# Sixteen normed tiles turned on TensorE, and twelve of w_out's given six buffers

## The edit

The sixteen tiles of ffn1's norm are no longer turned by DMA. TensorE multiplies each 128x128 block by an identity into PSUM banks 4 to 7, and ScalarE copies the 128x1024 result into HT. Tiles 0 to 3 are flipped before piece 0, tiles 4 to 7 inside it, tiles 8 to 11 behind piece 1's second chunk and 12 to 15 behind piece 2's. The identity goes first on GpSimd's queue; x's tiles are loaded four ahead instead of three; the gain is loaded right after tile 0; SyncE's loads of positions and of the next gain no longer stand behind the transposes. In w_out, tiles 32 to 43 rotate over six buffers, three of them at the place of ffn1's silu scratch, and of ffn2's weights load 1 starts behind tile 12 and loads 2 to 5 at w_out's end.

```diff
-        self.XN = [self.bf("AR", 6144 + i * 2048, [128, 1024]) for i in range(3)]
+        self.XN = [self.bf("AR", (6144, 8192, 10240, 0, 2048, 4096)[i], [128, 1024]) for i in range(6)]
+        self.ident = self.bf("AR", 30464, [128, 128])
...
+FLIPS = 16
+def xn_place(n):
+    if n < 32:
+        return n % 3
+    return (n - 32) % 6 if n < 44 else (n - 44) % 3
...
     def scale(self, e, t, gain):
...
-        if n >= 3:
-            e.wait_ge(k.sem(f"n_ht{n % 3}"), 16 * (n // 3))
+        earlier = [m for m in range(n) if xn_place(m) == xn_place(n)]
+        if earlier:
+            self.read(e, earlier[-1])
...
+    def flip(self, e, t):
+        k = self.k
+        e.wait_ge(k.sem("n_xn"), t + 1)
+        if t == 0:
+            e.wait_ge(k.sem("n_id"), 16)
+        if t >= 2:
+            e.wait_ge(k.sem("n_fe"), t - 1)
+        for j in range(8):
+            ins = e.matmul(k.pp[2 + t % 2][:, j * 128:(j + 1) * 128], k.XN[xn_place(t)][:, j * 128:(j + 1) * 128], k.ident,
+                           start=j % 4 == 0, stop=j % 4 == 3)
+        ins.then_inc(k.sem("n_fp"), 1)
+
+    def flipped(self, e, t):
+        k = self.k
+        e.wait_ge(k.sem("n_fp"), t + 1)
+        e.activation(k.HT[:, :, t * 128:(t + 1) * 128], k.pp[2 + t % 2].rearrange("p (a b) -> p a b", a=8), AF.Copy
+                     ).then_inc(k.sem("n_fe"), 1)
...
     def pe(self, e):
...
+            if self.i == 0 and p == 0:
+                for t in range(4):
+                    self.before.flip(e, t)
...
                 self.first(e, p, c)
                 if c == 0 and p > 0:
                     self.second(e, p - 1)
+                if self.i == 0 and p == 0:
+                    for t in (4 + 2 * c, 5 + 2 * c):
+                        self.before.flip(e, t)
+                if self.i == 0 and p in (1, 2) and c == 1:
+                    e.wait_ge(self.k.sem("f_x"), 8 * p)
+                    for t in range(4 + 4 * p, 8 + 4 * p):
+                        self.before.flip(e, t)
...
     def act(self, e):
         if self.i == 0:
-            for t in range(8):
+            for t in range(7):
                 self.square_x(e, t)
+                if 0 < t < 4:
+                    self.before.flipped(e, t - 1)
+                if t == 3:
+                    self.before.flipped(e, 3)
...
+                if self.i == 0 and p == 0:
+                    self.before.flipped(e, 4 + 2 * c)
+                    if c == 0:
+                        self.square_x(e, 7)
+                    self.before.flipped(e, 5 + 2 * c)
+                if self.i == 0 and p < 3 and (p, c) not in ((0, 0), (2, 1)):
+                    self.square_x(e, 6 + 4 * p + 2 * c)
+                    self.square_x(e, 7 + 4 * p + 2 * c)
+                if self.i == 0 and p in (1, 2) and c == 1:
+                    for t in range(4 + 4 * p, 8 + 4 * p):
+                        self.before.flipped(e, t)
...
     def pool(self, e):                      # Ffn
...
+            e.dma_start(out=k.ident, in_=k.dr["ident"]).then_inc(k.sem("n_id"), 16)
             self.load(e, 0)
...
     def pool(self, e):                      # WOut
...
-            if t in (3, 8, 12):
-                ffn.loads.start(e, (3, 8, 12).index(t) + 1)
+            if t == 12:
+                ffn.loads.start(e, 1)
         e.wait_ge(k.sem("wo_p"), 32)
-        for n in (4, 5):
+        for n in range(2, 6):
             ffn.loads.start(e, n)
```

More of the change, by code:

```diff
@@ L143, in _prep_consts @@
     c["rdec"] = cc.reshape(128, 32).astype(np.float32)
+    c["ident"] = np.eye(128, dtype=np.float32)
     c["g512"] = [float(g ** 512) for g in gam]
@@ L264, in load @@
         k = self.k
-        e.dma_start(out=k.X[:, t, :], in_=k.dr["x"][t * 128:(t + 1) * 128, :]).then_inc(k.sem(f"c_x{t}"), 16)
+        e.dma_start(out=k.X[:, t, :], in_=k.dr["x"][t * 128:(t + 1) * 128, :]).then_inc(k.sem(f"c_x{t % 8}"), 16)
     def sp(self, e):
         k = self.k
-        for t in range(4):
+        self.load(e, 0)
+        e.dma_start(out=k.gain, in_=k.dr["g_ffn1"]).then_inc(k.sem("n_gain0"), 16)
+        for t in range(1, 4):
             self.load(e, t)
-        e.dma_start(out=k.gain, in_=k.dr["g_ffn1"]).then_inc(k.sem("n_gain0"), 16)
         e.dma_start(out=self.LAM, in_=k.dr["lam"]).then_inc(k.sem("c_lam"), 16)
@@ L321, in factor, with read @@
         e.tensor_tensor(k.rs[:, n:n + 1], k.rs[:, n:n + 1], k.half[:, 0:1], ALU.pow).then_inc(k.sem("n_rs"), 1)
+    def read(self, e, n):
+        if n < FLIPS:
+            e.wait_ge(self.k.sem("n_fp"), n + 1)
+        else:
+            b = xn_place(n)
+            e.wait_ge(self.k.sem(f"n_ht{b}"), 16 * sum(1 for m in range(FLIPS, n + 1) if xn_place(m) == b))
     def scale(self, e, t, gain):
@@ L327, in scale @@
             e.wait_ge(k.sem(f"n_gain{self.i}"), 16)
-        if n >= 3:
-            e.wait_ge(k.sem(f"n_ht{n % 3}"), 16 * (n // 3))
-        e.scalar_tensor_tensor(k.XN[n % 3], k.X[:, t, :], k.rs[:, n:n + 1], gain, ALU.mult, ALU.mult
+        earlier = [m for m in range(n) if xn_place(m) == xn_place(n)]
+        if earlier:
+            self.read(e, earlier[-1])
+        e.scalar_tensor_tensor(k.XN[xn_place(n)], k.X[:, t, :], k.rs[:, n:n + 1], gain, ALU.mult, ALU.mult
                                ).then_inc(k.sem("n_xn"), 1)
@@ L335, in turn @@
         e.wait_ge(k.sem("n_xn"), n + 1)
-        e.dma_start_transpose(out=k.HT[:, :, t * 128:(t + 1) * 128], in_=k.XN[n % 3]).then_inc(k.sem(f"n_ht{n % 3}"), 16)
+        e.dma_start_transpose(out=k.HT[:, :, t * 128:(t + 1) * 128], in_=k.XN[xn_place(n)]
+                              ).then_inc(k.sem(f"n_ht{xn_place(n)}"), 16)
+    def flip(self, e, t):
[14 more added lines that the diff above has]
+                     ).then_inc(k.sem("n_fe"), 1)
     def ready(self, e, t):
         n = self.i * NT + t
-        e.wait_ge(self.k.sem(f"n_ht{n % 3}"), 16 * (n // 3 + 1))
+        if n < FLIPS:
+            e.wait_ge(self.k.sem("n_fe"), n + 1)
+        else:
+            self.read(e, n)
     def last(self, e, t, gain, out):
@@ L483, in second @@
         e.wait_ge(k.sem("f_at"), self.unit(p, nch - 1) + 1)
+        if self.i == 0 and p < 3:
+            e.wait_ge(k.sem("n_fe"), 8 + 4 * p)
         for j in range(8):
@@ L521, in square_x @@
     def square_x(self, e, t):
-        e.wait_ge(self.k.sem(f"c_x{t}"), 16)
-        if t > 0 and t + 3 < NT:
-            self.consts.load(e, t + 3)
+        e.wait_ge(self.k.sem(f"c_x{t % 8}"), 16 * (t // 8 + 1))
+        if t + 4 < NT:
+            self.consts.load(e, t + 4)
         self.before.square(e, t)
@@ L528, in act @@
         if self.i == 0:
-            for t in range(8):
+            for t in range(7):
                 self.square_x(e, t)
+                if 0 < t < 4:
+                    self.before.flipped(e, t - 1)
+                if t == 3:
+                    self.before.flipped(e, 3)
+        else:
+            for n in range(41, 44):
+                self.before.read(e, n)
         for p, (g, tb) in enumerate(self.pieces):
@@ L533, in act @@
                 self.silu(e, p, c)
-                if self.i == 0 and g == 0 and tb < 2:
-                    self.square_x(e, 8 + tb * 4 + 2 * c)
-                    self.square_x(e, 9 + tb * 4 + 2 * c)
+                if self.i == 0 and p == 0:
[9 more added lines that the diff above has]
+                        self.before.flipped(e, t)
                 if self.i == 0 and p == 3 and c == 1:
@@ L567, in dve @@
         if self.i == 0:
-            for t in range(8):
+            for t in range(6):
                 self.before.scale(e, t, k.gain)
@@ L575, in dve @@
                         self.add(e, p - 1, j)
-                if self.i == 0 and g == 0 and tb < 2:
-                    self.before.scale(e, 8 + tb * 4 + 2 * c, k.gain)
-                    self.before.scale(e, 9 + tb * 4 + 2 * c, k.gain)
+                if self.i == 0 and p < 3 and (p, c) != (2, 1):
+                    self.before.scale(e, 6 + 4 * p + 2 * c, k.gain)
+                    self.before.scale(e, 7 + 4 * p + 2 * c, k.gain)
                 if self.i == 0 and p == 3 and c == 1:
@@ L632, in sp @@
         if self.i == 0:
-            for t in range(NT):
-                self.before.turn(e, t)
             self.tables.sp(e)
@@ L2076 @@
     shared["ret_inv"] = C["ret_inv"]
+    shared["ident"] = C["ident"]
     shared["rope_inv"] = C["rope_inv"]
```

## The computation

```python
def _rms(x, w=None):
    y = x * lax.rsqrt(jnp.mean(x * x, axis=-1, keepdims=True) + EPS)
    return y * w if w is not None else y

def _swiglu(h, wg, wu, wd):
    return (jax.nn.silu(h @ wg) * (h @ wu)) @ wd

# x is (8, 2048, 1024) f32; D_FF is 2816
x = x + 0.5 * _swiglu(_rms(x, ffn1_norm), ffn1_w_gate, ffn1_w_up, ffn1_w_down)
h = _rms(x, mix_norm)
...                                   # h @ w_in, three mixing branches, gates -> merged
x = x + merged @ w_out
x = x + 0.5 * _swiglu(_rms(x, ffn2_norm), ffn2_w_gate, ffn2_w_up, ffn2_w_down)
x = _rms(x, final_norm)
```

## Where the time went without the edit

| what | value |
|---|---|
| median of 3 runs (lowest to highest) | 2519.93 us (2519.07 to 2525.76) |
| the profiled execution's own time, and the span of its slowest core | 2522.82 us, 2520.7 us |
| busy share of the span: PE, DVE, ACT, POOL | 91%, 48%, 35%, 23% |
| first matmul of ffn1 (L464); start of the unbroken run of its products after the stops (L464) | 46.84 us; 102.40 us |
| first matmul of w_out (L1940), of ffn2 (L464) | 1971.46 us, 2050.01 us |
| first weights of ffn1 (`ffn_gu`) issued | 1.84 us |
| first x tile squared; fourth x tile squared | 7.06 us; 13.46 us |
| one eviction by ACT of 128x1024 f32 from PSUM to bf16 (L1254) | 906 ns |
| one weight load 128x128, busy; steady step of eight 128x512 matmuls | 98 ns; 1.73 us |

### Its profile

The page is one execution under the profiler, slowest core; times in us unless marked ns, Lnnn a source line. Parts: engine busy times, 40 slices in busy tenths (PEclk is TensorE's granted clock), DMA queues, the critical chain, the costliest instruction groups (busy, mean ns, idle before and its releaser), DMA issues.

```text
span 2520.7 us, 39125 instructions; the slowest of 8 cores (2497.5 to 2520.7 us)
## 1 busy us (share of the span) xinstructions
PE 2291.4 (91%) x12622; PEld 1112.3 (44%) x12848; DVE 1197.4 (48%) x2103; ACT 873.7 (35%) x1524; POOL 587.0 (23%) x926
## 2 busy tenths in 40 slices
PE   1799999999999998998888887797999889999998
PEld 0244444444444443554554554554444334444443
DVE  2464334466565662333666666454221444343346
ACT  2111111245555552223666666855112121111113
POOL 2000000121111111442565555231343210000002
PEclk9899999999999999998999999998999989999999
DMA  9813321582452524223131113677113792320303
GB/s 204 141 17 51 51 33 18 109 168 45 70 78 34 76 43 66 39 43 61 27 52 25 27 27 66 90 124 134 26 26 46 135 154 34 51 38 14 51 1 134
DMA packets 281252, 165.39 MB, mean 66 GB/s; under 512 B 196448, under 2 KB 271584, under 8 KB 280928
## 3 DMA queue, kind: packets, MB, share of 16 engines
q0 software_dynamic: 76032, 76.55, 20.3%
q1 hardware_dynamic: 201424, 73.22, 15.1%
q10 hardware_dynamic: 3600, 13.11, 2.1%
HBM read 175.42 MB, written 16.78 MB: 76 GB/s over the span
## 4 chain that ended last, share of the span: by engine, by line
PE 75%; DMA 7%; DVE 5%; issue 4%; ACT 3%; POOL 2%; DVEq 2%; SPq 1%; ACTq 0%; POOLq 0%
PE pp L464 12%; PE pp L489 12%; PE pp L472 12%; PE pp L701 8%; PE pp L1828 4%; PE pp L942 4%; DMA sb_HT<-sb_AR 4%; PE pp L697 4%; PE pp L1167 3%; PE pp L1218 2%; PE pp L1848 2%; PE pp L1850 2%; ACT sb_W L1254 2%; PE pp L926 2%; PE pp L1523 1%
## 5 line engine op out<-in xcount | busy, mean ns | idle before, releaser
L464 PE MATMUL pp<-sb_HT,sb_W 128*128 128x512 bf16 x1383 | 335.2, 383 | 63.5 <-DMA sb_HT<-sb_AR 61.3
L515 ACT ACTIVATE sb_AR<-pp 128x512 f32<-128x512 f32 x176 | 105.1, 597 | 792.7 <-PE pp L464 775.4
L472 PE MATMUL pp<-sb_HT,sb_W 128*128 128x512 bf16 x1379 | 332.6, 381 | 3.0 <-DVE sb_X L1958 1.5
L489 PE MATMUL pp<-sb_W,sb_MT 128*128 128x512 bf16 x1378 | 314.9, 380 | 11.8 <-DVE sb_X L557 8.1
L551 DVE TENSOR_TENSOR sb_MT<-sb_AR,pp 128x512 bf16<-128x512 f32 x176 | 120.9, 687 | 402.1 <-PE pp L472 391.4
L1254 ACT ACTIVATE sb_W<-pp 128x1024 bf16<-128x1024 f32 (+1 forms) x320 | 265.6, 906 | 56.8 <-PE pp L1196 38.1
L557 DVE SCALAR_TENSOR_TENSOR sb_X<-pp,sb_X 128x512 f32<-128x512 f32 x384 | 259.3, 689 | 53.3 <-PE pp L489 52.9
L464 PEld LDWEIGHTS pp<-sb_HT,sb_W 128*128 128x128 bf16 x1408 | 138.4, 98 | 231.8 <-issue 68.8
L701 PE MATMUL pp<-sb_W,sb_HT 128*128 128x512 bf16 x1003 | 229.4, 379 | 1.1
L489 PEld LDWEIGHTS pp<-sb_W,sb_MT 128*128 128x128 bf16 x1408 | 136.1, 98 | 183.2 <-issue 25.0
L472 PEld LDWEIGHTS pp<-sb_HT,sb_W 128*128 128x128 bf16 x1408 | 138.5, 98 | 171.0 <-issue 7.5
(11 more groups left out here) (169 smaller groups left out, 3008.7 us busy)
## 6 DMA issues: line engine op xcount, KB each, us to landing
sb_W<-out POOLq DMA_DIRECT2D x16, 768.0 KB, 7.3
sb_W<-ffn_g POOLq DMA_DIRECT2D x10, 1024.0 KB, 11.0
sb_W<-ffn_u POOLq DMA_DIRECT2D x10, 1024.0 KB, 13.9
sb_W<-ffn_d POOLq DMA_DIRECT2D x10, 1024.0 KB, 9.2
xs<-sb_X SPq DMA_DIRECT2D x16, 512.0 KB, 4.1
y<-sb_MT SPq DMA_DIRECT2D x16, 512.0 KB, 2.7
sb_AR<-xs ACTq DMA_DIRECT2D x13, 512.0 KB, 9.1
sb_X<-x ACTq DMA_DIRECT2D x12, 512.0 KB, 10.0
```

Of the source, the lines that this page charges most:

```text
L464: ins = e.matmul(ps[u % 2], wg[:, kk, c * 128:(c + 1) * 128], k.HT[:, kk, tb * 512:(tb + 1) * 512], start=kk == 0, stop=kk == 7)
L472: ins = e.matmul(ps[2 + u % 2], wu[:, kk, c * 128:(c + 1) * 128], k.HT[:, kk, tb * 512:(tb + 1) * 512], start=kk == 0, stop=kk == 7)
L489: ins = e.matmul(ps[4 + o % 4], self.AT[p % 2][:, c, j // 2 * 128:(j // 2 + 1) * 128], wd[:, c, j % 2 * 512:(j % 2 + 1) * 512], start=c == ...
```

## Timing with the edit

The edit saved 0.83% of the run time.

The kernel after takes 2503.7 us (median; 2494.0 to 2505.8 us) against 2520.8 us: ratio 0.9917, interval 0.9889 to 0.9945. That is 17 us where 37 were forecast, and 4.7 us above the top of the range. These two medians count every execution; their ranges, and all medians, ranges and means further down, leave out those in which one die ran at a lowered clock (without them the two are 2503.3 and 2520.4 us). The profiled execution took 2503.69 us.

What follows compares the result with a forecast made beforehand. The prediction took TensorE as the busiest engine, held up by late turned tiles at the start and in w_out, where the DMA engines are full. 2520 less 20 (start) and 17 (w_out) gave 2483 us, range 2466 to 2499.

Steps and rivals of the forecast that it cites:

- the start: From kernel start through ffn1: first product moves from 46.8 to 30 us, 17 us, plus 3 us taken back; 20 us saved.
- the first weights: At the start: their load, issued at 1.84 us and landing 28.0 us later, ends last and sets the first product.
- the stops behind it: In the 55.6 us after the first product: of 31 us lost there, most stays and 3 us come back.
- the twelve flips behind the first four: Behind the first product: at least 0.8 us each by the weight loads, putting 10 us on TensorE.
- waits for ScalarE's copies: At the ends of pieces 0, 1 and 2: evictions of 906 ns behind two squares each stop TensorE some 12 us.
- 17 us for the kernel: In w_out: six buffers remove 16.8 us of stops, the slow clock gives a few back, postponed weights may cost some; 17 us.
- the two stops of TensorE: In w_out: VectorE's scale waits for a buffer a transpose still reads, stopping TensorE twice, 16.8 us; six buffers remove both.
- the postponed weights: At w_out's end: 4 MB compete with the last transposes and may hold pieces 2 and 3 of ffn2 for some us.

## Looking back

### Why the prediction was wrong: the start as forecast, w_out's saving not on the slowest core

**Main cause.** The metric is the slowest of eight cores, and w_out's part of the change pays on most cores but not on all. In the profiled execution a core either kept TensorE's pace in w_out (its products in 55.0 us, transposes and loads of the saved x landing in 4.3 to 5.2 us) or fell out of step, and then loads and transposes were in flight together most of the time and landed late (on the slowest core after 12.6 and 14.1 us, its products in 68.6 us). Five cores kept step and took 524.5 to 524.7 us from w_out's first product to the end; three did not and took 542.6 to 545.3, as much as the same cores before, within 3.2 us. The core that set the time, core 2, was one of the three. It ended 22.6 us above the mean of the cores: 13.6 us of that arose from w_out's first product on, 6.9 between ffn1 and w_out, 2.1 at the start. An estimate from these rows: had all three taken 524.6 us from w_out's first product on, core 2 would still be the slowest, at 2481 us, where 2483 were forecast.

**The start: right, 20 us forecast, 19.8 measured.** The forecast had the first product at 30 us, gated by the first weights, and it came at 29.7 us in the mean of the cores, from 47.0. Of the stops behind it, 3 us were to come back, and 2.5 did. With the start's part alone the kernel took 2502.7 us, 18 us less in the mean of its cores. Inside the sum two terms were somewhat large: each of the twelve flips behind the first four took 0.61 us, not 0.8, and waits for ScalarE's copies cost 7.9 us on core 0, not 12. Core 2 got less of it, 14.8 us.

**w_out: the step that failed is "17 us for the kernel".** It took the rows of one core, the slowest before, and carried the saving to all of them. A core in step saves more than forecast: the mean over the eight cores before, from w_out's first product to the end, was 543.6 us, so 19 us; a core out of step saves 3.2 us at most, and core 2, which set the time, 0.3. The slowest core decides, so the saving of the stage can't be added to the end unless every core gets it.

**The cause named for that saving was wrong too.** The forecast credited six buffers with the two stops of TensorE, 16.8 us, and charged the postponed weights with some microseconds. The six buffers did end the wait that it had read: VectorE waited 31.5 us for buffers that transposes still held on the slowest core before, and 3.6 us on the slowest core after. But TensorE gained little by it, since VectorE now waited 27.0 us for the saved x (5.5 before), and TensorE still stopped for 9.5 us among w_out's products and for 5.1 us behind them. What freed the cores is the time of the weights. With three buffers and postponed weights the kernel took 2483.1 us, and six of its cores passed w_out in 55.0 to 55.2 us. With six buffers and early weights it took 2521.5 us, as before the change. With three buffers the weights' time alone is worth 18 us in the mean of the cores (2489.8 to 2471.9), and seven cores' transposes land in 4.2 to 6.1 us instead of 9.0 to 12.4. With early weights the six buffers cost 15 us (2489.8 to 2505.2), at ffn2's start, where TensorE waits for ScalarE and VectorE.

The forecast's 4 MB of postponed weights count 2 MB that stood at w_out's end before; of the rest, 1.5 MB left the middle of the stage. They cost ffn2 nothing: no wait of TensorE there is for weights, and a core in step takes 469.5 us from w_out's last product to the end, against 469.6 us on core 0 before. The cores out of step take 473.9 to 479.3 us, as TensorE waits 2.5 to 8.2 us for VectorE's last adds of w_out.

The forecast had read DMA shares of over 1 in both stretches, and yet treated late transposes as a matter of buffers. The Trainium skill, "DMA: Bandwidth & Descriptors", section "Issuing engines are not separate DMA queues", says that transfers issued by ScalarE, SyncE and GpSimd end up on the same 16 DMA engines and interleave. This case's traces agree: loads on ScalarE's queue and transposes on SyncE's went from 4.4 us to 12.6 and 14.1 us together.

**What stays open.** What tips a core out of step is not known; it strikes other cores in other executions. With only half of the saved x loaded, all eight cores kept step and the kernel took 2479.5 us, but that is two executions, and an execution with six buffers, VectorE held to three tiles and all of x loaded had eight cores in step as well. So the traffic of x is not shown to be what tips them. Beside it, core 2 lost 10.7 us against itself between ffn1 and w_out, in code that the change doesn't touch (1432.5 to 1443.1 us), where the mean of the cores lost 3.6. No run was spent on that. Nor was it settled whether six buffers make the lapse likelier once the weights are late: in one call the full change took 2487.1 us, three buffers 2496.9 and six buffers with VectorE held to three tiles 2483.2, with executions from 2477 to 2499, 2483 to 2498 and 2479 to 2494 us.

### What to carry to other kernels

When a buffer is released late, ask first what makes its reader late: taking 1.5 MB of loads out of the stage's middle did what three more buffers did not; the buffers only moved the wait to the next transfer in line. When cores run alike and the slowest one counts, read a stage's saving on all of them: here, from w_out on, one change gave five cores 16 to 25 us and three at most 3. And look whether the prefetch that is moved has slack where it goes; here it cost nothing.

### What the runs showed of the hardware

- The same DMA transposes of 256 KB took 4.4 us to landing on one core and 14.1 us on another of the same execution, and the loads of 512 KB beside them 4.4 and 12.6. Where they took turns (both in flight 0.23 of the time) they were fast, where they overlapped (0.86) slow.
- The median packet is the same in both, 18 ns for the transposes' 256 bytes and 159 ns for the loads' 4096; the means are 28 and 51 ns, and 207 and 296 ns.
- The engines' share reads full in both (0.94 and 1.06), while the rate differs, 219 and 160 GB/s: the share doesn't tell in which of the two a core is.
- Cores at 55.0 us and at 68.7 us for the same 256 products stand beside each other on one chip, in one execution, with the same instructions.
- Halving the loads of x took the transposes to 3.2 to 3.8 us, under the 4.4 to 5.2 us of the cores that were in step already.
